# The shared expert's up and down products moved two turns of experts later in a two-layer MoE step

## The chip, the cores and the metric

One NeuronCore of a Trainium2 chip runs the whole program. The metric is the device time of one execution in microseconds, the median of several runs. Besides it there is one profiled execution, whose trace gives every duration below.

## The reference, cut to what matters

Two groups of 128 tokens (a context and a latent sequence, together 256) go through two layers. A layer is a token mixer and a mixture of experts. Here only the mixture matters:

```python
def swiglu(x, w_gate, w_up, w_down):
    return (jax.nn.silu(x @ w_gate) * (x @ w_up)) @ w_down

def moe_ffn(h, lw):                       # D_MODEL 1024, 64 experts, top 6, EXPERT_FF = SHARED_FF = 256
    scores = jax.nn.sigmoid(x @ lw['router_w'])
    ...                                   
    routed = moe_dispatch(x, eidx, gates, lw['exp_w_gate'], lw['exp_w_up'], lw['exp_w_down'])
    shared = swiglu(x, lw['sh_w_gate'], lw['sh_w_up'], lw['sh_w_down'])
    return (routed + shared).reshape(B, L, D)
```

All is in float32. Every routed expert has three matrices of 1 MB (1024 x 256 or 256 x 1024). The shared expert has the same three, and every token goes through it.

## The kernel before

Every engine has its own program in one file, written out by hand; semaphores order them. There is no scheduler: the order of the source is the order on the engine.

**The expert phase of a layer.** The 64 experts are sorted by their number of tokens. Four fixed experts go first, in two *pair rounds* (u = 0, 1; two experts, 64 tokens each). Then come ten *turns*, m = 0 to 9, of six experts each: a *quad round* (u = 2; four experts, 32 tokens each) and a *pair round* (u = 3; two experts, 64 tokens each). Here "turn 1" always means m = 1, the second turn.

**A round on TensorE** (`expert_round`): the gate products and then the up products of the round's experts (L1999, 64 matmuls in a pair round and 128 in a quad round), half of the gather of the next round's tokens (L1931), the scatter of the round before (L1938, 16 matmuls onto the sums in banks 0 to 3), then whatever is handed in as `between`, the transposes of the hidden values (L1498), the other half of the gather (L1931), and the down products (L2033). Ahead of the gate, up and down products it waits for the loads of their weights.

**Where the shared expert stands.** Its gate product (L1897) is done ahead of the first round. Its up product, `shared_up` (L1897 too, into bank 7), and its down product, `shared_down` (L1975, onto the sums), are handed in as `between` to the pair rounds of turns `UP_TURN` and `DOWN_TURN`, 1 and 2. Between the two, VectorE multiplies the halves of the hidden values (L1413) in the pair round of turn `UP_TURN`, right behind its product for the routed pair (L1409) and ahead of the copy of the transposes (L1403). The shared weights have buffers of their own through the phase, which no expert's load takes in this layer.

**Loops.** Turns 0 to `DOWN_TURN` are written out on TensorE (L2056) and on VectorE (L1427); turns `DOWN_TURN + 1` to 8 are one hardware loop on each (L2059, L1431), with waits on counts worked out from the loop's number. Turn 9 is written out at the end. ScalarE (silu, results of the down products L935, half of the gathered tokens L953) and SyncE have loops of their own, whose bounds don't depend on these numbers.

**The loads.** SyncE issues all weight loads, 1 MB each and 18 in a turn, in a fixed order (`turn_loads`, through `load_quad` at L565 and L567 and `load_pair` at L572 and L574). Each waits until the round that last used its buffer has done its gate, up or down products (`gate_done`, `up_done`, `down_done`). Buffers lie in `gu`, `dn`, `xh` and `arena`. No wait of SyncE in the phase is on the shared products; one, ahead of the next layer's shared down weights, is on `sh_down`.

Of the kernel before, what the change touches and what calls it, by code (L numbers as in the profile page):

```python
# [57 lines left out]
ROUNDS = 2 + 2 * TURNS  # L58
PER_TURN = 6

UP_TURN, DOWN_TURN = 1, 2
ARENA = 18816

TAKEN, NEVER = 3.0e38, -3.0e38
# [2100 lines left out]
```

How the kernel before makes its waits and increments, by code:

```python
        def projected(eng, l, k, part):  # L428
            if part == 0:
                eng.wait_ge(S["proj"], 4 * l + PIECE_AT[k])
            else:
                eng.wait_ge(S["weights_used"], number[("w_in", l, k)] + 1)
# [49 lines left out]
            def link(ins):  # L483
                count[0] += 1
                ins.then_inc(own, 1)
                eng.wait_ge(own, count[0])
# [3 lines left out]
            def settle(name):  # L491
                told[name] = told.get(name, 0) + 1
                eng.wait_ge(S[name], told[name])
# [2 lines left out]
        def over_flag(eng, l):  # L497
            eng.wait_ge(S["flag_ready"], l + 1)
            return eng.value_load(flag_i[0:1, l:l + 1], min_val=0, max_val=1)
# [10 lines left out]
        def over_loads(sp, l):  # L510
            o = ov[l]
            with sp.If(over_flag(sp, l) > 0):
                sp.wait_ge(S["up_done"], ROUNDS * (l + 1) - 1)
                sp.wait_ge(S["down_done"], ROUNDS * (l + 1) - 1)
                with sp.Fori(0, E) as e:
                    sp.wait_ge(o["pe"], e * (PE_STEPS * OW) + BEFORE)
                    x = expert_in(sp, l, bass.ds(e, 1))
                    for half, name in enumerate(("gate", "up")):
                        sp.dma_start(gu[:, expert_slot[l][1], half * NC_ * FF:(half + 1) * NC_ * FF],
# [4 lines left out]
                                 ).then_inc(o["w"], 16)  # L527
                sp.wait_ge(o["pe"], E * PE_STEPS * OW + BEFORE)
# [6 lines left out]
        @block.sync  # L536
# [102 lines left out]
                r0, used = ROUNDS * l, [S[n] for n in ("gate_done", "up_done", "down_done")]
                sp.wait_ge(S["order_ready"], l + 1)
```

## Time and profile before

| what | value |
|---|---|
| median of 3 runs | 1353.87 us (1352.8 to 1354.33) |
| the profiled execution | 1353.35 us, of which the span of the trace 1351.3 us |
| TensorE matmuls busy | 1236.7 us, 92% of the span |
| VectorE, ScalarE busy | 278.5 us, 233.9 us |
| read from HBM | 493.17 MB, 366 GB/s over the span |
| chain that ended last | PE 68%, DMA 26% |
| mean granted clock of TensorE | 0.967 |

The span is about 340 us for layer 0's loads and expert turns, as much for layer 1's, and the token mixers ahead of each. In the profile's rows PE is TensorE's matmuls, DVE VectorE, ACT ScalarE, SP or SPq SyncE. Numbers behind an L are lines of the source. Queue q1 is SyncE's loads; q8 and q14 are queues that bring program code, and the profile calls them "instruction". A TensorE instruction whose wait is for a load is shown with the tensor that was loaded.

### The profile page before, as it was taken

The numbers are of one execution on the slowest core, as the hardware profiler recorded it, in microseconds if no ns is written. First come the engines' busy times: TensorE is split into PE (matmuls) and PEld (weight loads), VectorE is DVE, ScalarE is ACT, GpSimd is POOL, SyncE is SP. The second block draws the span as 40 slices with busy tenths as digits, with TensorE's granted clock in tenths as the row PEclk, the third lists the DMA queues.
The fourth block names the chain that finished last, engine by engine and source line by source line (L and its number), as shares of the span: only waits on it lengthen the run. The fifth ranks groups of instructions, "written<-read, shape, count | busy, mean of one in ns | idle before, by whom it ended". The sixth has DMA issues, their size and how long they took to land.

```text
span 1351.3 us, 22695 instructions
## 1 busy us (share of the span) xinstructions
PE 1236.7 (92%) x9600; PEld 838.9 (62%) x9600; DVE 278.5 (21%) x714; ACT 233.9 (17%) x518; POOL 2.6 (0%) x13
## 2 busy tenths in 40 slices
PE   4999999999998898889999999999999788888987
PEld 2656587766765465556565658766767465556554
DVE  1254343111010110011034524411011010101012
ACT  1243222010000000000034521311010000000102
POOL 0000000000000000000000000000000000000000
PEclk8999999999999898889899999999999999889989
DMA  9986749999999999999965653999999999999992
GB/s 389 363 335 261 292 191 413 372 421 420 421 420 421 422 422 422 421 422 422 406 236 231 251 213 151 419 382 416 421 420 421 421 422 422 420 422 421 422 421 98
DMA packets 81025, 496.15 MB, mean 367 GB/s; under 512 B 10560, under 2 KB 12864, under 8 KB 24640
## 3 DMA queue, kind: packets, MB, share of 16 engines
q1 hardware_dynamic: 76896, 493.20, 89.0%
q10 hardware_dynamic: 4064, 2.00, 0.5%
q8 instruction: 51, 0.84, 0.2%
q14 instruction: 14, 0.11, 0.0%
HBM read 493.17 MB, written 2.00 MB: 366 GB/s over the span
## 4 chain that ended last, share of the span: by engine, by line
PE 68%; DMA 26%; SPq 2%; DVE 2%; issue 1%; ACT 0%; DVEq 0%; ACTq 0%
DMA dn<-in_exp_w_down 18%; PE PS L1999 15%; PE PS L2033 13%; PE PS L1931 8%; PE PS L1573 8%; PE PS L1938 7%; PE PS L1835 4%; DMA gu<-in_exp_w_gate 4%; PE PS L1529 2%; PE PS L1498 2%; PE PS L1897 2%; DMA gu<-in_w_ada 2%; DMA gu<-in_w_in 2%; PE PS L1975 1%; SPq L508 1%
## 5 line engine op out<-in xcount | busy, mean ns | idle before, releaser
L1999 PE MATMUL PS<-gu,arena 128*32 128x256 f32 (+1 forms) x3072 | 313.4, 380 | 1.8 <-issue 1.8
L2033 PE MATMUL PS<-arena 128*64 128x512 f32 (+1 forms) x336 | 180.1, 686 | 63.7 <-DMA dn<-in_exp_w_down 62.1
L1999 PEld LDWEIGHTS PS<-gu,arena 128*32 128x32 f32 (+1 forms) x3072 | 184.5, 117 | 78.6 <-issue 20.2
L2033 PE MATMUL PS<-dn,arena 128*32 128x512 f32 (+1 forms) x688 | 187.8, 640 | 0.0
L1931 PE MATMUL PS<-arena 128*128 128x128 f32 x1408 | 176.3, 278 | 0.5 <-ACT arena L953 0.5
L1931 PEld LDWEIGHTS PS<-arena 128*128 128x128 f32 x1408 | 164.1, 192 | 17.8 <-issue 16.7
L1938 PE MATMUL PS<-arena 128*128 128x256 f32 x704 | 160.2, 380 | 1.4 <-ACT arena L935 1.4
L1999 PE MATMUL PS<-arena 128*64 128x256 f32 (+1 forms) x672 | 152.0, 379 | 0.0
L1938 PEld LDWEIGHTS PS<-arena 128*128 128x128 f32 x704 | 130.2, 190 | 20.5 <-ACT arena L935 3.2
L1409 DVE TENSOR_TENSOR arena<-arena,PS 128x256 f32<-128x256 f32 x44 | 18.5, 421 | 561.9 <-ACT arena L949 561.9
L935 ACT ACTIVATE arena<-PS 128x512 f32<-128x512 f32 x88 | 52.5, 597 | 462.7 <-PE PS L2033 462.7
L2033 PEld LDWEIGHTS PS<-arena 128*64 128x64 f32 (+1 forms) x336 | 44.8, 145 | 119.5 <-issue 116.8
L1999 PEld LDWEIGHTS PS<-arena 128*64 128x64 f32 (+1 forms) x672 | 83.3, 124 | 21.6 <-issue 0.7
L1999 PE MATMUL PS<-xh,arena 128*64 128x256 f32 x352 | 80.5, 382 | 16.2 <-DMA gu<-in_exp_w_gate 16.2
L1999 PEld LDWEIGHTS PS<-xh,arena 128*64 128x64 f32 x352 | 46.6, 137 | 52.4 <-DMA gu<-in_exp_w_gate 21.4
L2033 PEld LDWEIGHTS PS<-dn,arena 128*32 128x32 f32 (+1 forms) x688 | 48.7, 128 | 45.6 <-issue 42.8
L1403 DVE COPY arena<-PS 128x512 f32<-128x512 f32 x44 | 30.4, 691 | 210.2 <-PE PS L1498 210.2
L949 ACT ACTIVATE arena<-PS 128x256 f32<-128x256 f32 x44 | 16.9, 383 | 314.3 <-PE PS L1999 314.3
L1573 PE MATMUL PS<-gu,xh 128*128 128x512 f32 (+1 forms) x192 | 66.0, 498 | 0.6 <-DMA gu<-in_w_in 0.6
L1573 PE MATMUL PS<-xh,gu 128*128 128x256 f32 x256 | 59.3, 390 | 3.0 <-DVE xh L1045 3.0
L1573 PEld LDWEIGHTS PS<-xh,gu 128*128 128x128 f32 x256 | 48.9, 195 | 13.9 <-issue 5.8
L1529 PE MATMUL PS<-gu,condw 128*32 128x512 f32 x384 | 47.4, 621 | 6.4 <-DMA gu<-in_w_ada 5.8
(248 smaller groups left out, 960.2 us busy)
## 6 DMA issues: line engine op xcount, KB each, us to landing
gu<-in_exp_w_gate SPq DMA_DIRECT2D x106, 1024.0 KB, 16.2
gu<-in_exp_w_up SPq DMA_DIRECT2D x86, 1024.0 KB, 17.6
dn<-in_exp_w_down SPq DMA_DIRECT2D x86, 1024.0 KB, 18.7
gu<-in_w_ada SPq DMA_DIRECT2D x24, 2048.0 KB, 9.9
arena<-in_exp_w_up SPq DMA_DIRECT2D x42, 1024.0 KB, 14.9
arena<-in_exp_w_down SPq DMA_DIRECT2D x42, 1024.0 KB, 16.5
xh<-in_exp_w_gate SPq DMA_DIRECT2D x22, 1024.0 KB, 11.1
gu<-in_w_in SPq DMA_DIRECT2D x8, 2048.0 KB, 13.5
```

The costliest lines, as they stand in the source:

```text
L935: return A(yy[:, :, half], PS[:, 7 - n, :].rearrange("p (t c) -> p c t", c=NC_), ACT.Copy)
L1403: return v.tensor_copy(turned_back, PS[:, 6, :])
L1409: tt(hh, sact, PS[:, 5, FF:2 * FF], ALU.mult).then_inc(S["hid_ready"], 1)
L1498: return pe.transpose(dst, src, ident[0:parts, 0:parts])
L1529: ins = mmul(PS[32 * j:32 * j + 32, 7, :], condw[:, 2 * quarter + c, :], wv[:, c, 512 * j:512 * j + 512], start=(quarter == 0 and c == 0), ...
L1573: ins = mmul(PS[0:lhs(k).shape[-1], bank, o:o + rhs(k).shape[-1]], lhs(k), rhs(k), start=(k == 0), stop=(k == NC_ - 1))
L1835: ins = mmul(PS[:, wo_bank(c), (c % 2) * T:(c % 2) * T + T], wo[k // 4][:, k % 4, c], mixT[:, k] if k < 4 else latent_T[:, k - 4], start=( ...
L1897: ins = mmul(PS[:, bank, j * T:j * T + T], w[:, u, k, j], hT[:, k, :], start=(k == 0), stop=(k == NC_ - 1))
L1931: ins = mmul(PS[:, 4, (c % 4) * P:(c % 4) * P + P], h_tok[:, g, c], onehot[b][:, g], start=(g == 0), stop=(g == 1))
L1938: ins = mmul(PS[:, c // 2, (c % 2) * T:(c % 2) * T + T], yy[:, c], selT, start=(first and c % 2 == 0), stop=False, skip_group_check=True)
L1999: ins = mmul(PS[w * h:w * h + w, 5, FF * half:FF * half + FF], xg[:, k, w * h:w * h + w], weights[half][:, k], start=(k == 0), stop=(k == ...
L2033: ins = mmul(PS[w * h:w * h + w, 7 - n, :], hidT[:, j * P + w * h:j * P + w * h + w], weights[:, j, 512 * n:512 * n + 512], start=(j == 0) ...
```

## The change

```diff
-UP_TURN, DOWN_TURN = 1, 2
+UP_TURN, DOWN_TURN = 3, 4
```

These are all the lines that differ. `UP_TURN` names the pair round that carries the shared up product and VectorE's multiply, `DOWN_TURN` the one that carries the shared down product; and turns 0 to `DOWN_TURN` are the ones written out. So on TensorE and VectorE turns 0 to 4 are written out in each layer instead of 0 to 2, and the loop runs over turns 5 to 8 instead of 3 to 8. Each layer's work is the same.

On TensorE, the pair round of turn 1 in layer 0 (L1931 gather, L1938 scatter, L1897 shared up, L1498 transposes, L2033 down products), before:

```order
L1931 MATMUL PS<-arena 128x128 x8
L1938 MATMUL PS<-arena 128x256 x8
L1897 MATMUL PS<-xh,gu 128x256 x16
L1498 MATMUL PS<-cst,arena 128x128 x4
L1931 MATMUL PS<-arena 128x128 x8
L2033 MATMUL PS<-arena 64x512
```

and with the change, which leaves the transposes right behind the scatter:

```order
L1931 MATMUL PS<-arena 128x128 x8
L1938 MATMUL PS<-arena 128x256 x8
L1498 MATMUL PS<-cst,arena 128x128 x4
L1931 MATMUL PS<-arena 128x128 x8
L2033 MATMUL PS<-arena 64x512
```

The shared up product has left this round, and nothing else in it differs.

On TensorE, the end of the last written-out turn and the way into the loop. Before, this is the pair round of turn 2, with the shared down product L1975:

```order
L1938 MATMUL PS<-arena 128x256 x8
L1975 MATMUL PS<-arena,dn 128x256 x16
L1498 MATMUL PS<-cst,arena 128x128 x4
L1931 MATMUL PS<-arena 128x128 x8
...
L2033 MATMUL PS<-dn,arena 64x512
L2059 UNCONDITIONAL_BRANCH
```

With the change the same place in turn 2 has no product of the shared expert and no way into the loop behind it, but the next quad round's gate products:

```order
L1938 MATMUL PS<-arena 128x256 x8
L1498 MATMUL PS<-cst,arena 128x128 x4
L1931 MATMUL PS<-arena 128x128 x8
...
L2033 MATMUL PS<-dn,arena 64x512
L1999 MATMUL PS<-gu,arena 32x256 x35
```

The branch into the loop comes two turns later in each layer, and the two shared products stand in the two pair rounds ahead of it, as they did.

## Rows read from the trace of the kernel before

**Rows 1.** The page: the span, and DMA busy tenths in 40 slices.

```profile
span 1351.3 us, 22695 instructions
...
DMA  9986749999999999999965653999999999999992
```

**Rows 2.** The chain that ended last, layer 0: start us, us, what.

```profile
322.44 6.91 PE PS L1897 x32
331.58 3.61 PE PS L2033 x16
...
367.16 6.91 PE PS L1975 x32
...
420.75 4.99 PE PS L2033 x16
...
465.49 6.50 PE PS L2033 x16
...
644.57 5.71 PE PS L2033 x16
```

**Rows 3.** Timeline, PE, first matmul of pair rounds: start, us, [idle before, releaser].

```profile
309.87 0.40 PE L1999 MATMUL PS<-xh,arena 128*64 128x256 f32 x1 [1.18 <-DMA gu<-in_exp_w_gate]
...
354.59 0.40 PE L1999 MATMUL PS<-xh,arena 128*64 128x256 f32 x1 [1.15 <-DMA gu<-in_exp_w_gate]
...
400.75 0.43 PE L1999 MATMUL PS<-xh,arena 128*64 128x256 f32 x1 [2.59 <-DMA gu<-in_exp_w_gate]
...
445.53 0.43 PE L1999 MATMUL PS<-xh,arena 128*64 128x256 f32 x1 [1.50 <-DMA gu<-in_exp_w_gate]
...
1005.98 0.40 PE L1999 MATMUL PS<-xh,arena 128*64 128x256 f32 x1 [1.14 <-DMA gu<-in_exp_w_gate]
...
1052.15 0.43 PE L1999 MATMUL PS<-xh,arena 128*64 128x256 f32 x1 [2.60 <-DMA gu<-in_exp_w_gate]
...
1096.86 0.43 PE L1999 MATMUL PS<-xh,arena 128*64 128x256 f32 x1 [1.18 <-DMA gu<-in_exp_w_gate]
```

**Rows 4.** Timeline, PE: quad rounds 2 and 3 begin; the hole of turn 3.

```profile
335.09 2.15 PE L1999 MATMUL PS<-gu,arena 128*32 128x256 f32 x36
...
379.81 1.50 PE L1999 MATMUL PS<-gu,arena 128*32 128x256 f32 x24
...
413.60 1.95 PE L1931 MATMUL PS<-arena 128*128 128x128 f32 x16
...
420.75 1.09 PE L2033 MATMUL PS<-arena 128*64 128x512 f32 x1 [5.20 <-DMA dn<-in_exp_w_down]
```

**Rows 5.** DMA issues of 308-309, 353-354, 379.5-380.3, 425.5-426.2, 471.8-472.5, 253.8-254.2: KB, us to landing.

```profile
dn<-in_exp_w_down SPq DMA_DIRECT2D x1, 1024.0 KB, 20.9
...
dn<-in_exp_w_down SPq DMA_DIRECT2D x1, 1024.0 KB, 22.1
...
dn<-in_exp_w_down SPq DMA_DIRECT2D x1, 1024.0 KB, 10.6
...
dn<-in_exp_w_down SPq DMA_DIRECT2D x1, 1024.0 KB, 9.8
...
dn<-in_exp_w_down SPq DMA_DIRECT2D x1, 1024.0 KB, 8.2
...
dn<-in_exp_w_down SPq DMA_DIRECT2D x1, 1024.0 KB, 4.9
```

**Rows 6.** DMA queues, 300-435: q8's row; 435-650: the only instruction row.

```profile
q8 instruction: 7, 0.11, 0.3%
...
q14 instruction: 1, 0.01, 0.0%
```

**Rows 7.** Windows: stretch, length, busy of each engine, PEclk, DMA share, GB/s.

```profile
641.90:648.80 6.90, 4.23 (x10) 1.38 (x12) 0.00 (x0) 0.51 (x1) 0.00 (x0) 0.51 1.01 421
```

**Rows 8.** Waits, 400-645 and then 290-400: us in total, times, longest.

```profile
PEld PS L1999 <- issue: 4.3, 5, 1.0
...
PEld PS L1999 <- issue: 6.5, 5, 2.1
```

## The prediction

> **What bounds the kernel now.** I read the page's slices first. The DMA engines are at nine tenths or more in most of the 40 slices [rows 1]; the two expert phases, some 290 to 645 us and 915 to 1300 us, are where nothing but nines stands. Then I read the chain that ended last. In the expert phases it is not a run of matmuls: once per turn it goes through a weight load, and TensorE appears only for the work behind that load [rows 2]. The timeline of TensorE shows the same from its side: every pair round begins with a wait for a gate load [rows 3], and from the fourth turn on (m = 3) there is a second hole of 5.2 us before the pair round's down product, ended by the landing of the down weights [rows 4].
>
> So the expert phases run at the pace of the loads. A turn needs 18 loads of 1 MB, and the pair rounds of turns m = 1 to 4 start at 309.87, 354.59, 400.75 and 445.53: distances of 44.72, 46.16 and 44.78 us. In layer 1 the last three start at 1005.98, 1052.15 and 1096.86: 46.17 and 44.71 [rows 3]. In the loop the down products that follow a load start at 420.75 in turn 3 and 644.57 in turn 8 [rows 2], which is 223.82 / 5 = 44.76 us a turn. I take that as the bare period of the loads. TensorE's own work in a turn is shorter than that by the holes.
>
> The shared expert's two products take 6.91 us each [rows 2]. The first question is therefore whether moving them touches the loads at all.
>
> **Part 1: turns m = 1 and 2 lose 6.91 us each.** In turn 1 the down product starts 3.61 us before the next round at 335.09, so at 331.5 [rows 2, 4]; without the shared up product TensorE would be ready at 324.6. The down weights were issued between 308 and 309 and took 20.9 us, so they land at 329.9 at the latest [rows 5]. TensorE would wait some 5.3 us, as it does at 420.75 in turn 3. [...] So the round ends at 329.9 + 4.99 to 6.50 = 334.9 to 336.4, against 335.09 now. Turn 2: the load issued between 353 and 354 took 22.1 us, so it lands by 376.1, and the round ends at 381.1 to 382.6 against 379.81, up to 2.8 us later [rows 4, 5]. **Nothing is gained here: the product stood in a hole that the load would otherwise have made.**
>
> Does the later end cost anything? The quad round of turn 3 runs from 379.81 to 400.75 less its wait of 2.59, so 18.35 us. Started at 382.6 it ends at 401.0, against a gate load that lands for the start at 400.75 [rows 3, 4]: 0.2 us at most. The loads issued at the end of turn 2's pair round (xh, arena and dn buffers) took 10.6 us to land, where a load of this size that met a short queue took 4.9 us [rows 5]; 5.7 us of the 10.6 is queue, and an issue 2.8 us later is still in time.
>
> **Part 2: turns m = 3 and 4 gain 6.91 us each.** In turn 3 TensorE is ready for the down product at 413.60 + 1.95 = 415.55 and waits to 420.75 [rows 4]. With the shared up product ahead it is ready at 422.5, 1.7 us after the weights. But it comes from work and not from a hole, so the product takes 3.6 us instead of 4.99: it ends at 426.1 against 425.74. In turn 4 it is ready at 465.49 - 5.2 + 6.91 = 467.2 and ends at 470.8, against 465.49 + 6.50 = 471.99 now. So +0.4 and -1.2 us, on an engine whose lead over the loads hides both: the loads issued at these two round ends took 9.8 and 8.2 us against 4.9 for the short queue [rows 5], which leaves 4.9 and 3.3 us of queue. Cost 0. If the cover were gone, each late issue would cost its lateness, 0.4 us.
>
> VectorE's product of the shared hidden values goes along with the up product, one instruction per layer on an engine that is busy a fifth of the span. SyncE's order is untouched: none of its waits within a layer is on the shared products. The wait on the shared down product that it has for the next layer's shared weights comes behind the last turn in either version. Cost 0.
>
> **Part 3: two more turns written out.** TensorE's and VectorE's programs grow by two turns in each layer. The trace shows what that costs elsewhere. Between 300 and 435 us, three turns of which the first part is written out, the instruction queue q8 moved 7 blocks, 0.11 MB; from 435 to 650, in the loop, q8 has no row at all, and only one block of another queue is there [rows 6]. So the written-out turns fetch program and the loop does not: 7 / 3 = 2.3 blocks a turn, and about 5 more in each layer after the change. By volume they are nothing: 0.08 MB beside the 18 MB of weights of each turn. [...] The one place where this could be seen is the distance of 46.16 us in layer 0 and 46.17 in layer 1, each 1.4 us over the bare period, each in a stretch with such fetches; in the loop no turn is over it on average [rows 2, 3]. I read this as 1.4 us for 7 blocks in either layer, 0.2 us a block, and the price of 5 more as 1.0 us per layer on every later landing. [...] I take 0.2 because it is the observed mean, in both layers alike. Below zero there is nothing in it.
>
> [...]
>
> Not all of that reaches the end. The last load that the chain passes in layer 0 ends at 644.57; behind it the down product takes 5.71 us, since the clock is at the lower level up to about 648.8 [rows 2, 7]. A landing 1.0 us later loses 1.0 us and does 1.0 us less of its work at half speed, which gives back 0.5. **The sum: 2 x (1.0 - 0.5) = +1.0 us.** It is made on the profiled execution, 1353.35 us with a span of 1351.3; the median of the runs is 1353.87, and the difference goes on it as it is: 1354.9 us.
>
> [...]
>
> **The rivals.**
> (a) *The loop's passes cost something now, and four fewer give it back.* What an engine loses without a visible releaser ahead of the expert products is 4.3 us in 5 places in the loop, and 6.5 us in 5 places in the written-out part [rows 8]. So it is not the branch. If the 0.9 us per place were the branch and on the path, 4 x 0.86 = 3.4 us less: 1350.4.
> (b) *TensorE did bound turns 1 and 2*, and 6.9 us less there lets the loads come earlier. Against it are its waits for gate loads in both. Up to 2 x 6.9: about 1340.
> (c) *The blocks cost nothing*, and the 46.2 us distances had another cause: 1353.9, no change.
> [...]
> (e) *The shared product overruns the hole and the queue runs dry*: 1.7 us in each of four rounds, 1360.7. The clock and 3.3 to 4.9 us of queue speak against it.
>
> **Chances.** Forecast 0.63; (a) 0.03; (b) 0.02; (c) 0.15; (d) 0.14; (e) 0.03. About 0.2%, 2.7 us, is what a measurement of this kernel can tell from no change. Faster by more than that: (a), (b), 0.05. Slower: (d), (e) 0.17, and a little of the forecast. Same: the rest, 0.77. The range takes in (c) with the spread of the runs, and the lower half of (d): 1352.3 to 1358.5.
>
> **What would show it.** Right: in the profile after, the pair rounds of turns 1 and 2 have the 5 us hole with the down weights as its releaser, and those of 3 and 4 have none; the shared products stand there with 6.9 us; the start distances of the loop's turns are 44.76; q8 has some 5 more blocks per layer, all before the loop; and the waits for loads of turns 5 to 8 end about 1 us later than now, counted from 309.87 and its like in layer 1. Wrong: DMA slices under full in the fourth and fifth turn (e), landings in turns 5 to 8 that come earlier than now (a, b), or 3 us later or more (d).

## The result, and the profile after

| | median | lowest to highest | runs |
|---|---|---|---|
| before | 1353.73 us | 1352.16 to 1355.11 | 6 |
| after | 1361.40 us | 1361.12 to 1362.56 | 6 |

The ratio is 1.0059, with a 95% interval of 1.0046 to 1.0072. The change is slower by 7.7 us, where +1.0 was forecast, and 1361.4 lies above the range of 1352.3 to 1358.5. The profiled execution took 1361.12 us with a span of 1359.3, so the span grew by 8.0, and the two traces can be set against each other.

The page after: the span, the DMA slices, and the row of queue q8, which brings program (packets, MB, share of the 16 engines). In the page of before this row had 51 packets.

```profile
span 1359.3 us, 22623 instructions
...
DMA  9886749999999999999955753999999999999992
...
q8 instruction: 62, 1.02, 0.3%
```

The expert phases are as full of loads as in [rows 1]. The program queue moved 11 program blocks more; a program block is some 16 KB (1.02 MB in 62).

The chain after, layer 0, through the turns that the change touches and to the last turn (start us, us, what); it answers to [rows 2]:

```profile
331.88 4.98 PE PS L2033 x16
...
376.58 6.51 PE PS L2033 x16
...
413.99 6.91 PE PS L1897 x32
...
423.13 3.61 PE PS L2033 x16
...
459.04 6.91 PE PS L1975 x32
...
468.18 3.58 PE PS L2033 x16
...
646.36 6.45 PE PS L2033 x16
```

The down products of turns 1 and 2 are now the slow ones (4.98 and 6.51 us) and end at 336.9 and 383.1; those of turns 3 and 4 come behind the shared products and take 3.6 us. The timeline of TensorE shows the hole itself, in turn 1, and the stretch in turn 3 in which there is none (start, us, [idle before, releaser]):

```profile
331.88 1.08 PE L2033 MATMUL PS<-arena 128*64 128x512 f32 x1 [6.28 <-DMA dn<-in_exp_w_down]
...
413.83 7.07 PE L1897 MATMUL PS<-xh,gu 128*128 128x256 f32 x32
420.74 0.61 PE L1498 MATMUL PS<-cst,arena 128*128 128x128 f32 x4
```

So far the mechanism is as the prediction has it, though turn 8's down product starts 1.8 us later than before (646.36 against 644.57) and not 1.0. The largest piece of the difference appears behind the tenth turn's quad round (m = 9). Here is the chain of before at that place in both layers, and the start of the next mixer (L1573) in between:

```profile
665.00 3.57 PE PS L2033 x32
668.57 3.60 PE PS L1999 x32
...
696.55 21.88 PE PS L1573 x80
...
1295.77 6.09 PE PS L2033 x16
...
1316.57 3.57 PE PS L2033 x32
1320.14 3.60 PE PS L1999 x32
...
1332.42 3.68 PE PS L2033 x16
```

and the same rows of after:

```profile
667.52 3.57 PE PS L2033 x32
671.09 2.69 issue
673.78 3.67 PE PS L1999 x32
...
701.83 22.93 PE PS L1573 x80
...
1303.20 5.71 PE PS L2033 x16
...
1323.63 3.57 PE PS L2033 x32
...
1328.09 3.67 PE PS L1999 x32
...
1340.44 3.68 PE PS L2033 x16
```

Before, the last pair round's gate product (L1999) starts in the moment in which the quad round's down product (L2033) ends: 665.00 + 3.57 = 668.57. After, 2.69 us of "issue" lie between them in layer 0 and 1328.09 - 1323.63 - 3.57 = 0.89 us in layer 1. TensorE waits there for nothing that the profile shows, no load and no engine. The waits of TensorE after, grouped (idle us, times, longest), have 4 such waits in front of L1999. Two are waits of 0.9 us ahead of the first fixed round of each layer, which every kernel here has; before had only those. The other two are the new ones:

```profile
PE PS L1999 <- issue: 5.4, 4, 2.7
```

**The ledger.** Differences of starts along the two chains add up to the span's 8.0 us:

| piece | us |
|---|---|
| layer 0: landing of turn 8's down weights (644.57 to 646.36), with 0.13 from the start of the program | +1.79 |
| its down product, 5.71 to 6.45, at a mean granted clock of 0.63 before and 0.56 after | +0.74 |
| "issue" ahead of the last pair round | +2.69 |
| mixer of layer 1, the L1573 piece 21.88 to 22.93 | +1.05 |
| layer 1: landings, from mixer to turn 8 (427.93 to 429.03, counted from the gather L1931 at 867.84 and 874.17) | +1.10 |
| its down product, 6.09 to 5.71, at a mean granted clock of 0.59 before and 0.63 after | -0.38 |
| "issue" ahead of the last pair round | +0.89 |
| smaller pieces | +0.1 |

What stands in the source between the two products that the "issue" parts? In both kernels, between `quad(TURNS - 1)` and `pair(TURNS - 1, last=True)`, TensorE has the following code (L2066 after, the same in before), for experts with more tokens than their round holds. It is called the body here, so that "block" can stay with the program blocks of 16 KB:

```python
with pe.If(over_flag(pe, l) > 0):
    ...
    with pe.Fori(0, E) as e:
        for w in range(OW):
            ...
```

With this input no expert is overfull: TensorE's matmuls, 9600 in the page, have none from those lines. So TensorE *jumps forward over the body's instructions*, once in each layer. Removing the body took 3 and 2 program blocks off q8 (experiments 5 and 6: 62 to 59, 51 to 49), so in each layer it is one program block long or a little more.

### The profile page after: what moved, and what is told of

Read it like the earlier page. It is cut to its first block, busy times and chain, and to the rows that moved or that the text cites. A ratio compares the mean times of both kernels' runs of the same rounds, so it can differ in the third digit from the quotient of the medians.

```text
span 1359.3 us, 22623 instructions
## 1 busy us (share of the span) xinstructions
PE 1238.1 (91%) x9600; PEld 845.2 (62%) x9600; DVE 278.5 (20%) x714; ACT 233.9 (17%) x518; POOL 2.6 (0%) x13
## 3 DMA queue, kind: packets, MB, share of 16 engines
q8 instruction: 62, 1.02, 0.3%
## 4 chain that ended last, share of the span: by engine, by line
PE 69%; DMA 26%; DVE 2%; SPq 1%; issue 1%; ACT 0%; DVEq 0%; ACTq 0%
DMA dn<-in_exp_w_down 19%; PE PS L1999 15%; PE PS L2033 13%; PE PS L1931 8%; PE PS L1573 8%; PE PS L1938 7%; PE PS L1835 4%; DMA gu<-in_exp_w_gate 3%; PE PS L1529 2%; PE PS L1498 2%; PE PS L1897 2%; DMA gu<-in_w_ada 2%; DMA gu<-in_w_in 2%; PE PS L1975 1%; PE PS L1726 1%
## 5 line engine op out<-in xcount | busy, mean ns | idle before, releaser
L1999 PE MATMUL PS<-gu,arena 128*32 128x256 f32 (+1 forms) x3072 | 313.4, 380 | 1.8 <-issue 1.8
L2033 PE MATMUL PS<-arena 128*64 128x512 f32 (+1 forms) x336 | 180.2, 687 | 65.3 <-DMA dn<-in_exp_w_down 63.7
L1999 PEld LDWEIGHTS PS<-gu,arena 128*32 128x32 f32 (+1 forms) x3072 | 184.4, 117 | 78.8 <-issue 20.4
L2033 PE MATMUL PS<-dn,arena 128*32 128x512 f32 (+1 forms) x688 | 187.9, 640 | 0.0
L1931 PE MATMUL PS<-arena 128*128 128x128 f32 x1408 | 176.3, 278 | 0.5 <-ACT arena L953 0.5
L1931 PEld LDWEIGHTS PS<-arena 128*128 128x128 f32 x1408 | 164.1, 192 | 17.8 <-issue 16.7
L1938 PE MATMUL PS<-arena 128*128 128x256 f32 x704 | 160.2, 380 | 1.4 <-ACT arena L935 1.4
L1999 PE MATMUL PS<-arena 128*64 128x256 f32 (+1 forms) x672 | 152.0, 379 | 0.0
L1938 PEld LDWEIGHTS PS<-arena 128*128 128x128 f32 x704 | 130.2, 190 | 20.5 <-ACT arena L935 3.2
L2033 PEld LDWEIGHTS PS<-arena 128*64 128x64 f32 (+1 forms) x336 | 44.8, 145 | 121.1 <-issue 118.4
L1999 PE MATMUL PS<-xh,arena 128*64 128x256 f32 x352 | 80.3, 381 | 21.1 <-DMA gu<-in_exp_w_gate 17.4
L1999 PEld LDWEIGHTS PS<-arena 128*64 128x64 f32 (+1 forms) x672 | 83.3, 124 | 19.7 <-issue 0.7
L1999 PEld LDWEIGHTS PS<-xh,arena 128*64 128x64 f32 x352 | 46.6, 137 | 54.4 <-issue 24.3
L2033 PEld LDWEIGHTS PS<-dn,arena 128*32 128x32 f32 (+1 forms) x688 | 48.7, 128 | 45.7 <-issue 42.8
L1573 PE MATMUL PS<-gu,xh 128*128 128x512 f32 (+1 forms) x192 | 66.0, 498 | 0.4 <-DMA gu<-in_w_in 0.4
L1573 PE MATMUL PS<-xh,gu 128*128 128x256 f32 x256 | 60.4, 397 | 3.0 <-DVE xh L1045 3.0
L1573 PEld LDWEIGHTS PS<-xh,gu 128*128 128x128 f32 x256 | 50.3, 199 | 13.5 <-issue 4.9
```

The source lines that it names most:

```text
L1573: ins = mmul(PS[0:lhs(k).shape[-1], bank, o:o + rhs(k).shape[-1]], lhs(k), rhs(k), start=(k == 0), stop=(k == NC_ - 1))
L1931: ins = mmul(PS[:, 4, (c % 4) * P:(c % 4) * P + P], h_tok[:, g, c], onehot[b][:, g], start=(g == 0), stop=(g == 1))
L1938: ins = mmul(PS[:, c // 2, (c % 2) * T:(c % 2) * T + T], yy[:, c], selT, start=(first and c % 2 == 0), stop=False, skip_group_check=True)
L1999: ins = mmul(PS[w * h:w * h + w, 5, FF * half:FF * half + FF], xg[:, k, w * h:w * h + w], weights[half][:, k], start=(k == 0), stop=(k == ...
L2033: ins = mmul(PS[w * h:w * h + w, 7 - n, :], hidT[:, j * P + w * h:j * P + w * h + w], weights[:, j, 512 * n:512 * n + 512], start=(j == 0) ...
```

## The experiments

The theories were these. **The jump:** the two more written-out turns shift where the code behind the jump lies, and TensorE then waits there for code that isn't there yet. **The place:** the products' new place costs time itself. **The traffic:** the program blocks delay the loads, by more than the forecast 1 us a layer. Every kernel is compared with runs of before on its own chip.

### Place and length of the program apart: 1 to 4

Experiment 1 leaves the products in turns 1 and 2, and writes out turns 0 to 4 as the change does (an extract; the same replacement in TensorE's and VectorE's lines):

```diff
-UP_TURN, DOWN_TURN = 1, 2
+UP_TURN, DOWN_TURN, LEAD, WRITTEN = 1, 2, 0, 5
-                for m in range(DOWN_TURN + 1):
+                for m in range(LEAD, WRITTEN):
-                with pe.Fori(DOWN_TURN + 1, TURNS - 1) as m:
+                with pe.Fori(WRITTEN, TURNS - 1) as m:
```

> The shared products stay in turns 1 and 2 as in the kernel before, but five turns are written out in each layer, as in the changed kernel. Theory A (what costs is the written-out program: blocks of program code that pass the same DMA engines as the weights, and stalls where an engine's program is not there yet): the time of the changed kernel, 1361.4 us within 1.5, with some 11 blocks more on q8 than before and a stall without a visible releaser of 1 to 3 us ahead of the last pair round of a layer. Rival B (the shared products cost in their new turns, since they overrun the hole there): the time of the kernel before, 1353.7 us within 1.

Measured: 1362.55 us, ratio 1.0054 (1.0041 to 1.0066), the whole loss of the change without its move. The program queue has the 62 program blocks of after.

Experiment 2 is the opposite: the products stand in turns 3 and 4, and turns 0 to 2 are a loop, so that the program has three turns' code ahead of the last loop, as before (one as a loop's body, two written out). These are TensorE's lines; VectorE has a like loop.

```diff
-UP_TURN, DOWN_TURN = 1, 2
+UP_TURN, DOWN_TURN, LEAD, WRITTEN = 3, 4, 3, 5
-                for m in range(DOWN_TURN + 1):
+                with pe.Fori(0, LEAD) as m:
+                    quad(m)
+                    pair(m)
+                for m in range(LEAD, WRITTEN):
-                with pe.Fori(DOWN_TURN + 1, TURNS - 1) as m:
+                with pe.Fori(WRITTEN, TURNS - 1) as m:
```

> The shared products stand in turns 3 and 4 as in the changed kernel, but turns 0 to 2 are a loop of their own, so that only turns 3 and 4 are written out. The program is about as long as that of the kernel before (one loop body and two turns in place of three turns, ahead of the same loop). Theory A: 1353.7 us within 1.5, with no stall ahead of the last pair round. Rival B: 1361 us, with the pair rounds of turns 3 and 4 ending as in the changed kernel and loads that land 2 us later from there on.

Measured: 1354.01 us, ratio 0.9995 (0.9987 to 1.0004), q8 51 blocks, no new "issue" wait. The move is free: **the place is out**, and the loss comes with the written-out turns.

Experiments 3 and 4 are experiment 1's edit with other numbers: four turns written out with the products in 1 and 2 (`1, 2, 0, 4`), and two turns with the products in 0 and 1 (`0, 1, 0, 2`).

> The shared products in turns 1 and 2, four turns written out. Theory A in its smooth form (each block costs the same): half of the loss, 1357.6 us. Theory A in its placed form (what counts is where the program's blocks begin relative to the loop's end): landings about 0.5 to 1 us later per layer, and the stall ahead of the last pair round may be anything from 0 to 3 us, so 1354.5 to 1360. Rival B: 1353.7 us.

> The shared products one turn earlier than in the kernel before, in turns 0 and 1, and two turns written out. Theory A: some 5 blocks less on q8; the last landings of each layer 0 to 1 us earlier, but turn 0 has no hole of 5 us and the shared up product stands there in TensorE's path, which the loads of turn 1 may feel: 1352 to 1357 us. Rival B (place matters through the hole): 6.9 us more per layer where there is no hole, 1360 us or more.

Measured: experiment 3 1365.94 us, ratio 1.0078 (1.0066 to 1.0090); experiment 4 1364.18 us, ratio 1.0067 (1.0054 to 1.0080). Between the medians, 2 written-out turns cost 10.0 us, 3 nothing (before), 4 cost 11.7 and 5 cost 8.3, so the loss does not grow with their number. Experiment 3 lies above both figures that the program theory gave it (1357.6, and 1354.5 to 1360), and experiment 4 has the time that rival B, the place, gave it. Experiment 12 decides that below. The program queue moved 46, 51, 57 and 62 blocks. By the traffic theory the loss should follow these, and it does not. The chain of experiment 3 at the jump, in both layers:

```profile
668.37 3.57 PE PS L2033 x32
671.94 4.03 issue
675.98 5.17 PE PS L1999 x32
...
1326.25 3.57 PE PS L2033 x32
1329.82 3.21 issue
1333.04 3.67 PE PS L1999 x32
```

Of these four the slowest has the most stall in sum, 4.03 and 3.21 us. Behind the first the same 32 products take 5.17 us in place of 3.60. Experiment 1 had 4.08 and 0.85 us, with 5.30 behind the first; experiment 4 had 2.93 us in layer 1, and in layer 0 1.04 us a little later, after 20 of the 32 gate products.

### Taking the jump away, and making it longer: 5 to 8

Experiment 5 is the changed kernel, experiment 6 the kernel before, each with TensorE's body for overfull experts taken out:

```diff
-                with pe.If(over_flag(pe, l) > 0):
-                    pe.wait_ge(S["xg_a"], ROUNDS * (l + 1))
...
-                    pe.wait_ge(o["y"], 2 * OW * E + BEFORE)
```

> The changed kernel without the code for overfull experts in TensorE's program: a branch body that stands between the last quad round and the last pair round of a layer, and that no execution on these inputs enters. What is left out is that handling alone. Theory A1 (3.6 us of the loss are stalls where TensorE jumps over this body to program that is not there yet): both stalls ahead of the last pair rounds vanish, 2.69 and 0.89 us, and the time falls to 1357 to 1358; what is left over the kernel before is the later landings, 1.6 and 1.1 us, and the clock. Rival A2 (the stalls come from the way out of the loop, whatever stands behind it): 1361.4 us, stalls as they are.

> The kernel before without the same never-entered body in TensorE's program. It has no stall there, so theory A1 expects no change but for some 4 program blocks less in all: 1353.7 us within 1. If the body costs by its length and not by its place, 1350 to 1352 us.

Measured: experiment 5 1355.55 us, ratio to before 1.0007 (0.9997 to 1.0017); experiment 6 1353.33 us, 0.9989 (0.9980 to 0.9997). So by the ratios, removing the body gives the changed kernel 0.52%, 7 us, back, and the kernel before 0.11%, 1.5 us. The chain of experiment 5 at the place:

```profile
666.31 3.57 PE PS L2033 x32
669.88 3.60 PE PS L1999 x32
```

No "issue" is left, and layer 1 is the same. The way out of the loop is still there, so the rival A2 of the expectation is out. The written-out turns are all still there too (59 program blocks). What they cost without the jump is read against the kernel that lacks the same body, experiment 6 on the same chip: 1355.55 - 1353.33 = 2.2 us; between the means of the 12 runs of each it is 2.2 too, with a 95% interval of 1.1 to 3.2.

Not all of the 7 us was stall. The two traces differ by 6.4 us (1359.3 and 1352.9). Of these, 3.7 are the two stalls with the slower products behind them, 1.1 and 0.4 are the down products of turn 8 (6.45 and 5.71 us against 5.32 and 5.35), and 1.05 is the mixer's piece L1573. The down product of layer 0 stands ahead of both jumps, so its 1.1 us cannot come from them.

Experiments 7 and 8 go the other way. They take the kernel *before*, and add filler matmuls (128x512, by the kernel's own helper `fill`) at the end of the body that TensorE never enters: 32 in experiment 7, 64 in experiment 8. Nothing more is executed. The program queue moved 52 blocks in experiment 7 and 53 in experiment 8, against 51, so by an estimate from these counts 32 products are half a block in each layer and 64 a whole one.

```diff
+                    fill(32)
```

> [...] Nothing that runs is changed. Theory A1 in its placed form: the target of the jump moves by half a block in layer 0 and by a whole one in layer 1, and a stall of 1 to 4 us comes up in at least one of the layers: 1355 to 1360 us, with as many blocks on q8 as before or one more. Rival: code that is never executed costs nothing, 1353.7 us.

> [...] If only the position within a block counts, nothing changes in either layer: 1353.7 us. If the distance of the jump counts, a stall of 1 to 4 us in both layers: 1357 to 1362 us.

Measured: 1364.25 us, ratio 1.0061 (1.0047 to 1.0076), and 1364.61 us, 1.0070 (1.0055 to 1.0086). Code that is never executed costs 9.7 and 10.1 us between the medians, 0.6 to 0.7% by the ratios. Both are above the ranges expected (1355 to 1360, 1357 to 1362), which had no term for the clock behind a stall. The chain of experiment 7 in both layers:

```profile
665.07 3.57 PE PS L2033 x32
668.64 4.29 issue
672.92 5.11 PE PS L1999 x32
...
1323.04 3.57 PE PS L2033 x32
1326.61 3.60 issue
1330.21 5.36 PE PS L1999 x32
```

4.29 and 3.60 us of stall, and 1.5 and 1.8 us more for the gate products behind them; together 11.2 us in this one trace, against 9.7 between the medians. The window over the first of these products (length, busy time and count of TensorE, its weight loads, VectorE, ScalarE and GpSimd, then granted clock, DMA share, GB/s) says why they are slow:

```profile
672.90:678.00 5.10, 5.08 (x33) 3.16 (x33) 0.00 (x0) 0.00 (x0) 0.00 (x0) 0.71 0.99 392
```

TensorE has no gap in it (5.08 of 5.10 us), but the mean granted clock is 0.71, a mixture of the two levels: it is 0.50 from 672.9 to 675 us, 0.56 from 675 to 676 and 1.00 from 676 to 678. So behind this stall of 4.29 us about the first 3 us of the product run at the lower level, 0.50.

Experiment 8 also bears on a finer question. q8 moved 53 blocks, two more than before for the two layers. That the 64 matmuls fill exactly one block is the author's estimate; whole blocks are all that the queue's row counts. If it holds, the code behind each jump lies where it did within its block, and only one or two blocks further on. If the place within a block alone counted, there would then be no stall, as before. There are stalls of 3.42 and 3.86 us, which speaks for the jump's *length*. It is not all that counts, since the change stalls with the body as long as before.

### A shorter jump that leaves nothing out: 9 and 10

`for w in range(OW)` writes the handling of two windows out behind each other. As a hardware loop it needs about half the instructions. Experiment 9 does it to the kernel before, experiment 10 to the changed one.

```diff
-                        for w in range(OW):
-                            pe.wait_ge(o["y"], e * (2 * OW) + (2 * w + BEFORE))
+                        with pe.Fori(0, OW) as w:
+                            pe.wait_ge(o["y"], e * (2 * OW) + w * 2 + BEFORE)
...
```

The other waits of the body are rewritten in the same way. The program queue moved one block less in each, 50 and 61 against 51 and 62.

> The kernel before with the never-entered body of TensorE at half its length: its two windows per expert are an inner loop and not written out. All that the kernel handles is kept. Theory A1: the kernel before has no stall at the jump, so no change, 1353.7 us within 1, unless the code that now lies one third of a block earlier brings one up (1355 to 1364).

> The changed kernel with the same shorter body. If the stalls hang on how far the jump goes, both go or shrink, and the time is 1355.5 us as without the body. If they hang only on the place of the target within a block, it is open: anything from 1355.5 to 1364, and a stall of 1 to 4 us shows in at least one layer in the upper half of that.

Measured: experiment 9 1353.64 us, ratio 0.9995 (0.9986 to 1.0004); experiment 10 1356.27 us, 1.0004 (0.9995 to 1.0013). The chain of experiment 10 in both layers:

```profile
667.54 3.57 PE PS L2033 x32
671.11 3.60 PE PS L1999 x32
...
1320.37 3.57 PE PS L2033 x32
1323.94 3.60 PE PS L1999 x32
```

The stalls are gone, and with them most of the loss, though the five turns are written out and the products stand in turns 3 and 4. Against experiment 9, its counterpart on the same chip, 2.6 us are left between the medians and 1.6 between the means (0.4 to 2.8).

### The two other lengths without the jump: 11 and 12

Experiment 11 is experiment 3 without the body, experiment 12 is experiment 4 without it.

> Shared products in turns 1 and 2, four turns written out, and TensorE's never-entered body left out (its handling alone is missing). With it, this kernel took 1365.9 us and stalled 4.0 and 3.2 us. Theory A1: the stalls are all of its loss but 0 to 2 us: 1353.5 to 1355.5. If written-out turns cost through the blocks beside the weights: 1356 or more.

> Shared products in turns 0 and 1, two turns written out, TensorE's never-entered body left out. With it: 1364.2 us, with stalls of 1.0 and 2.9 us and landings in turn 8 that came 2.3 and 1.4 us later. What is left after the stalls go is the price of the shared up product in turn 0, where there is no hole: 1356 to 1358 us. If the whole loss of the early version was the jump, 1353.7.

Measured: experiment 11 1354.39 us, ratio 1.0000 (0.9991 to 1.0009), where it had been 1.0078. Experiment 12 1356.15 us, 1.0014 (1.0005 to 1.0023), where it had been 1.0067. So the worst length of all is as good as before once the jump is gone, and within 0.11% of the kernel before without its body (0.9989). Experiment 12 keeps 0.14%. It has the fewest program blocks of all (43), so more program is not the reason; the trace points to the shared products in turns 0 and 1. The same window of the kernel before and of experiment 12, around the end of the pair round of turn 0 (the last two numbers are DMA share and GB/s):

```profile
295.00:300.00 5.00, 5.00 (x68) 3.74 (x61) 0.42 (x1) 0.91 (x2) 0.00 (x0) 1.00 1.02 421
```

```profile
295.00:300.00 5.00, 5.00 (x58) 2.13 (x58) 0.00 (x0) 1.19 (x2) 0.00 (x0) 1.00 0.49 172
945.00:950.00 5.00, 5.00 (x33) 2.36 (x35) 1.90 (x4) 0.60 (x1) 0.00 (x0) 1.00 0.65 267
```

TensorE is busy without a gap and the DMA engines run part empty, in both layers (the kernel before has a share of 1.02 in 945 to 950 too). My reading is that in turn 0 TensorE has not yet its lead over the loads, so that 6.91 us more there hold buffers back; that would be the mechanism of rival (e), in another turn.

## Why the prediction was wrong, step by step

**What bounds the kernel, and Part 1: right.** The holes of turns 1 and 2 were forecast at some 5.3 us, followed by a down product of 4.99 to 6.50 us (the products behind the holes of turns 3 and 4 in [rows 2]), with round ends at 334.9 to 336.4 and 381.1 to 382.6. The trace has a hole of 6.28 us, products of 4.98 and 6.51 us at a mean granted clock of 0.73 and 0.55, and ends at 336.9 and 383.1, half a microsecond past the upper ends, since turn 1's down weights, issued at 308.88, took 22.9 us and landed at 331.7 and not by 329.9. Nothing followed from it, as experiment 2 shows: 0.9995.

**Part 2: right.** In turns 3 and 4 the products end at 426.7 and 471.8 against forecasts of 426.1 and 470.8, and the load queue covers it. The window of after over the end of turn 3's shared round:

```profile
421.00:426.00 5.00, 5.00 (x34) 3.00 (x33) 2.65 (x5) 0.60 (x1) 0.00 (x0) 1.00 1.02 423
```

The clock is 1.00, as the step with 3.6 us needs it, and the DMA engines are full. Rival (e) did not occur in these turns.

**Part 3: right in kind and nearly in size, by a reading that was wrong.** Five more program blocks per layer were forecast, all ahead of the loop. These are the program queue's rows of after from 435 to 520 us and from 520 to 650 (packets, MB, share), where [rows 6] has none of q8:

```profile
q8 instruction: 4, 0.07, 0.3%
```

```profile
q8 instruction: 1, 0.02, 0.1%
```

The one behind 520 us falls in the loop, against the forecast. The whole page has 11 more, 5.5 a layer. Landings of turn 8 were forecast 1.0 us later in each layer, and came 1.65 (1.79 less the 0.13 of the start) and 1.10 us later. That the clock would give half of it back held in layer 1 at best (-0.38) and had the wrong sign in layer 0 (+0.74). How much of this is due to the blocks stays a reading: counted from the second fixed round's down product, turn 8's starts after 394.41 and 395.10 us before, 396.06 and 396.21 after, 395.47 and 396.18 in experiment 5, 395.67 and 394.80 in experiment 3. Layers and kernels differ by more than blocks explain. Against their counterparts, the kernels with five turns written out (after, experiments 1, 5 and 10 against before, before, 6 and 9) land 1.0 to 1.8 us later in all eight layers; but experiment 2, with no block more than before, lands 1.0 later in layer 0 too (395.43). In the time, experiments 5, 10 and 11 are at 1.0007, 1.0004 and 1.0000 of before, -1.2 to +2.3 us over their intervals. Against the kernels with the same body, 5 and 10 keep 2.2 and 1.6 us (means, 1.1 to 3.2 and 0.4 to 2.8); the +1.0 of the sum is under both, and just under the first interval.

No run shows the 0.2 us a block, and it does not come out of the trace that it was read from. No view here shows a single DMA engine either, so how a block would hold up a load was not shown. In before, q8 moved 3 blocks between the starts at 309.87 and 354.59, which is 44.72 us, and also 3 between 354.59 and 400.75, which is 46.16 us. In the longer stretch the load queue moved more, 19.35 MB against 18.72, at the same 420 GB/s. So the extra 1.4 us were no lost transfer time: more of the loads lay between those two starts, and the blocks don't explain that. Three blocks took 0.4% of the 16 engines' time in 44.72 us; worked out from this, five cost 0.3 us, an estimate.

**The step that failed** is in Part 3 and in rival (a). Part 3 read from the missing q8 row that the loop fetches no program [rows 6], and rival (a) went on to "So it is not the branch" from the mean of waits ahead of expert products [rows 8]. Both rows speak of the loop's own backward branch. They say nothing about the other branch on TensorE's way, the forward one around the body for overfull experts. It was in the source, and it lies between two rounds of the last turn, where the chain runs through TensorE and no load covers a late start. The prediction costed program only where it passes through the DMA engines. The term it lacked is 2.69 + 0.89 us of stall, and the 0.07 us that the products behind each took longer. The sum gave +1.0; with the stalls it would have been +4.6, against the 8.0 of the ledger. Of the other 3.4, landings and the clock behind them make 2.25 (1.79 + 0.74 + 1.10 - 0.38 = 3.25, where the sum had 1.0), and the mixer's +1.05 and the smaller pieces make the rest.

At the forward jump the traces show stalls of 0.9 to 4.3 us, which come when only skipped code is made longer (experiments 7 and 8), and are gone when it is made shorter (experiment 10). They do not show a fetch itself. Fewer passes of the loop gave nothing back here: the ratio was 1.0054 with two more turns written out and 1.0078 with one.

**The rivals.** (a) looked at branches, which do matter here (0.9 to 4.3 us at the forward one), but at the loop's, and with the wrong sign: more written-out code made another one worse. (b) and (c) are out by the result. (d) was slower too, at about 1358 and by the program blocks' way through the DMA engines, with a chance of 0.14. It was on the right side, but no run shows its 1.4 us for a block: without the jump the written-out turns cost 2.2 us with all else in them. That the forecast gave "slower" only 0.18 follows from the missing term.

**What stays open.** Not settled is which distance stalls. Experiment 1 and the change have the same instructions up to the jump, in another order, and stalled 4.08 and 2.69 us in layer 0, and the kernel before, with a body as long as theirs, did not stall. The traces show when program blocks arrive, but not which ones they are. In the kernel before, 2 blocks of q8 arrived between 650 us and its jump at 668.57. In after only 1 arrived between 650 us and the jump at 671.09, and 2 followed by 680; these are its program queue's rows for 650 to 671 and for 671 to 680 us:

```profile
q8 instruction: 1, 0.02, 0.3%
```

```profile
q8 instruction: 2, 0.03, 1.4%
```

That would fit the theory of the jump, in which its code arrives late. But experiment 7 had the arrivals of before (2 up to 668.5 us) and stalled with 4.29 us, so the count alone is not the rule. The mixer's +1.05 us is not settled either: the L1573 piece takes 22.8 to 22.9 us in the change and in experiments 1, 3, 7 and 10, and 21.88 in before and in all others. The clock is lower around its start (0.74 in 701.3 to 705.3 of after, 1.00 in 696 to 700 of before). But experiment 10 had no stall ahead of it and experiment 8, with 21.88, had one of 3.42 us, so it cannot be put down to the stalls.

A shift of the code ahead of the jump, with the body as it is and nothing else changed, was not tried; it would be the direct test of which distance stalls.

## What to carry to other kernels

When turns are unrolled or any code is added to an engine that ends the chain, look at every forward jump over a rarely entered body that comes behind it: keep that body short (a loop in place of written-out copies, which took the change from 1.0059 to 1.0004 of before in experiment 10), or put it where a load covers a late start, which was not tried here. In the profile, look for "issue" in front of the first instruction behind a branch, and test the idea by padding the body that is never entered, since this changes nothing that is executed. Compare a kernel without the body with one that lacks the same body, and not with the first kernel. And price a stall on TensorE together with the work behind it (4.29 us and 1.5 us in experiment 7).

## What the runs showed of the hardware

Code that was never executed cost 9.7 us in 1354 between the medians (ratio 1.0061): 32 matmuls in a skipped body, experiment 7. A stall at a forward jump was 0.9 to 4.3 us long. After the six stalls of 3.42 to 4.29 us the next 32 products took 5.1 to 5.4 us in place of 3.60, at a mean granted clock of 0.68 to 0.71; after 2.69, 2.93 and 3.21 us (the change, experiment 4 and experiment 3) they took 3.67 at a granted clock of 1.00. So the price behind the stall was 1.5 to 1.8 us, with the lower clock, in the former cases, and 0.07 us, without it, in the latter.

The distance from the second fixed round to turn 8's down product, the same work in both layers, varied between the layers of one kernel by 0.7 us in the kernel before and by 2.4 us in experiment 11 (397.37 and 394.97). A difference of that size between two single traces says nothing about its cause.
